# A Fourier layer with its two transforms in the other order, and adaLN between them, in a four-layer diffusion step

### Which function is being tuned?

```python
def rmsnorm(x, g):
    y = x * lax.rsqrt(jnp.mean(x * x, axis=-1, keepdims=True) + EPS)
    return y * g

def fourier_mix(x, w_out):                      # 640 tokens x 1024, in 8 groups of 128 features
    b, n, d = x.shape
    xg = x.astype(jnp.float32).reshape(b, n, FFT_GROUPS, d // FFT_GROUPS)
    f = jnp.fft.fft2(xg, axes=(1, 3), norm="ortho").real
    return f.reshape(b, n, d).astype(x.dtype) @ w_out
...
        m_ctx = modulation(c_ctx[None, :], mod_w[i], mod_b[i])      # silu(c) @ w + b, split in 6
        m_lat = modulation(c, mod_w[i], mod_b[i])
        hp = rmsnorm(xp, g4[0]) * (1.0 + m_ctx[1]) + m_ctx[0]       # 128 context tokens
        hs = rmsnorm(xs, g4[0]) * (1.0 + m_lat[1]) + m_lat[0]       # 512 latent tokens
        op = fourier_mix(hp, fft_w_out[j])
        os_ = fourier_mix(hs, fft_w_out[j])
```

### What does the change do?

`x` is loaded a second time, token-major, as `xt` (5 tiles of 128 tokens by 1024 features), ahead of the constants and of the feature-major `x`. The norm of a token is now the sum of a row: five ScalarE passes with an accumulated output, a root of 128 x 5, a reciprocal of 128 x 5 on VectorE, and five ScalarE passes that scale the rows. The transform over tokens comes first and takes `xt` as weights and the matrices `dlat` and `dctx` as moving data. Scale is applied by the ScalarE passes that empty the PSUM banks into `yfreq`; shift is the same for all tokens, so that it only adds to frequency 0, where a one-column pass has it as bias. The transform over features comes second and writes one PSUM tile for all groups, where two took turns. The slabs of scale and shift are read in pairs, so that groups 0 to 3 have theirs after 8 slabs and 4 to 7 after 16; 13 slabs instead of 16 come before the first group. The sums by a matrix of onesThe sums by a matrix of ones and the 8 modulated tiles fall away for this norm, and ScalarE issues 21 loads where it issued 16.

```diff
-M_FOURIER = (3, 3, 3, 2, 3, 2, 2, 0)
+M_EARLY = 13
+M_FOURIER = (3, 3, 3, 3, 3, 3, 3, 0)
...
+        xt = place("xt", [P, NW, D], at=acc_at)
...
+        def first_order(q):
+
+            return q % 2 * KD + q // 2 if q < M_FIRST else q
+
+        def freq_banks(g):
+
+            return (pu[:, 0, 0, :], pu[:, 0, 1, :]) if g % 2 else (st[:, 0, :], st[:, 1, :])
+
+        def freq_ctx(g, c):
+
+            return (pm, pt)[g % 2][:, c * CTX:(c + 1) * CTX]
...
-            def norm_sums(n_tiles=KD):
-                if norm[0]:
-                    pe.wait_ge(root_ready, norm[0])
-                for k in range(n_tiles):
-                    m = squares[0]
-                    pe.wait_ge(sq_ready, m + 1)
-                    for h in range(2):
-                        mm = pe.matmul(st[:, h, 0:HT], ones[:, :], sq[:, m % 2, h * HT:(h + 1) * HT],
-                                       start=(k == 0), stop=(k == n_tiles - 1))
-                    mm.then_inc(sq_summed, 1)
-                    squares[0] += 1
-                norm[0] += 1
-
             def fourier():
-                def over_features(g):
-                    pe.wait_ge(h_ready, h_tiles[0] + g + 1)
-                    if g:
-                        pe.wait_ge(yf_ready, g)
-                    for n in range(NW):
-                        o = (st[:, n // 2, (n % 2) * 256:(n % 2) * 256 + 256] if n < 4 else pm[:, 0:256])
-                        mm = pe.matmul(o, acc[:, g, n * P:(n + 1) * P], dfeat[:, :], start=True, stop=True,
+                def over_tokens(g):
+                    if g >= 2:
+                        pe.wait_ge(yf_ready, g - 1)
+                    for n in range(NL):
+                        if g == 0:
+                            pe.wait_ge(xn_ready, n + 1)
+                        for c in range(2):
+                            pe.matmul(freq_banks(g)[c], xt[:, n, g * P:(g + 1) * P], dlat[:, c, n, :],
+                                      start=(n == 0), stop=(n == NL - 1))
+                    if g == 0:
+                        pe.wait_ge(xn_ready, NW)
+                    for c in range(2):
+                        mm = pe.matmul(freq_ctx(g, c), xt[:, NL, g * P:(g + 1) * P], dctx[:, c, :], start=True, stop=True,
                                        skip_group_check=True)
                     mm.then_inc(yp_ready, 1)
-                def over_tokens(g):
+                def over_features(g):
                     pe.wait_ge(yf_ready, g + 1)
-                    t = tile[0]
-                    if t >= 2:
-                        pe.wait_ge(tile_read, t - 1)
-                    for n in range(NL):
-                        for c in range(2):
-                            pe.matmul(pu[:, t % 2, 0, :], yfeat[:, g % 2, n, c * P:(c + 1) * P], dlat[:, c, n, :],
-                                      start=(n + c == 0), stop=(n + c == NL))
+                    if g:
+                        pe.wait_ge(tile_read, g)
                     for c in range(2):
-                        mm = pe.matmul(pu[:, t % 2, 1, 0:CTX], yfeat[:, g % 2, NL, c * P:(c + 1) * P], dctx[:, c, :],
+                        pe.matmul(pu[:, 1, 0, :], dfeat[:, c * P:(c + 1) * P], yfreq[:, g % 2, c, 0:LAT],
+                                  start=(c == 0), stop=(c == 1))
+                    for c in range(2):
+                        mm = pe.matmul(pu[:, 1, 1, 0:CTX], dfeat[:, c * P:(c + 1) * P], yfreq[:, g % 2, c, LAT:T],
                                        start=(c == 0), stop=(c == 1))
                     mm.then_inc(tile_done, 1)
                     tile[0] += 1
-                over_features(0)
+                over_tokens(0)
                 for g in range(KD):
                     if g < KD - 1:
-                        over_features(g + 1)
-                    over_tokens(g)
+                        over_tokens(g + 1)
+                    over_features(g)
...
-            pe.wait_ge(consts_landed, 16 * 4)
-            pe.wait_ge(x_landed, 16 * (KD + n_consts))
-            norm_sums()
+            pe.wait_ge(consts_landed, 16 * n_consts)
...
                 def split_hi(g):
                     act.wait_ge(tile_done, tile[0] + g + 1)
                     for part, (p, q) in enumerate(SEG):
-                        op = act.activation(hs[:, g, 0, p:q], pu[:, (tile[0] + g) % 2, part, 0:q - p], ACT.Copy)
+                        op = act.activation(hs[:, g, 0, p:q], pu[:, 1, part, 0:q - p], ACT.Copy)
                     op.then_inc(fhi_ready, 1)
                 for g in range(KD):
                     act.wait_ge(yp_ready, g + 1)
                     if g >= 2:
                         act.wait_ge(tile_done, tile[0] + g - 1)
-                    for b in range(2):
-                        act.activation(yfeat[:, g % 2, 2 * b:2 * b + 2, :],
-                                       st[:, b, :].rearrange("p (n c) -> p n c", n=2), ACT.Copy)
-                    act.activation(yfeat[:, g % 2, 4, :], pm[:, 0:2 * P], ACT.Copy).then_inc(yf_ready, 1)
+                    act.wait_ge(h_ready, KD // 2 * (g // (KD // 2) + 1))
+                    y = yfreq[:, g % 2, :, :]
+                    lat, con = coef[:, 0, g, 0:1], coef[:, 0, g, 1:2]
+                    act.activation(y[:, 0, 0:1], freq_banks(g)[0][:, 0:1], ACT.Identity, scale=lat,
+                                   bias=first_shift[:, g, 0:1])
+                    act.activation(y[:, 0, 1:LAT], freq_banks(g)[0][:, 1:LAT], ACT.Copy, scale=lat)
+                    act.activation(y[:, 1, 0:LAT], freq_banks(g)[1], ACT.Copy, scale=lat)
+                    act.activation(y[:, 0, LAT:LAT + 1], freq_ctx(g, 0)[:, 0:1], ACT.Identity, scale=con,
+                                   bias=first_shift[:, g, 1:2])
+                    act.activation(y[:, 0, LAT + 1:T], freq_ctx(g, 0)[:, 1:CTX], ACT.Copy, scale=con)
+                    act.activation(y[:, 1, LAT:T], freq_ctx(g, 1), ACT.Copy, scale=con).then_inc(yf_ready, 1)
                     if g:
                         split_hi(g - 1)
                 split_hi(KD - 1)
...
+            for n in range(NW):
+                act.dma_start(xt[:, n, :], a["xt"][n]).then_inc(x_landed, 16)
+            for name, t in (("modb", modb), ("ng", ng), ("dfeat", dfeat), ("dlat", dlat), ("dctx", dctx), ("ones", ones),
+                            ("ident", ident)):
+                load(name, t, consts_landed)
             for k in range(KD):
-                act.dma_start(x[:, k, :], a["x"][k]).then_inc(x_landed, 16)
-            for name, t in (("modb", modb), ("ng", ng), ("ones", ones), ("ident", ident)):
-                load(name, t, consts_landed)
-            if 1 in layers:
-                load("cw", cw, x_landed)
-            if 0 in layers:
-                for name, t in (("dfeat", dfeat), ("dlat", dlat), ("dctx", dctx)):
-                    load(name, t, x_landed)
-            act.wait_ge(consts_landed, 16 * 4)
+                act.dma_start(x[:, k, :], a["x"][k]).then_inc(c_landed, 16)
+            load("cw", cw, c_landed)
+            act.wait_ge(x_landed, 16 * NW)
+            act.wait_ge(eps_made, 1)
+            for n in range(NW):
+                act.activation(st[:, :, :], xt[:, n, :].rearrange("p (b n) -> p b n", b=2), ACT.Square,
+                               accum_out=tstat[:, 0, n:n + 1])
+                act.drain()
+            act.activation(tstat[:, 1, 0:NW], tstat[:, 0, 0:NW], ACT.Sqrt, bias=eps[:, :], scale=1.0 / D
+                           ).then_inc(root_ready, 1)
+            act.wait_ge(root_read, 1)
+            for n in range(NW):
+                act.activation(xt[:, n, :], xt[:, n, :], ACT.Copy, scale=tstat[:, 2, n:n + 1]).then_inc(xn_ready, 1)
             high_part(0, None)
-            act.wait_ge(x_landed, 16 * (KD + n_consts))
-            act.wait_ge(eps_made, 1)
-            norm_squares(x, None, 0)
             act.wait_ge(silu_ready, 2)
             act.dma_start(silu_d, silu[:, :, :].rearrange("p g n -> p (g n)")).then_inc(silu_stored, 16)
...
-            def modulate(ca, cb):
-
-                take_root()
-                for k in range(KD):
-                    dve.tensor_tensor(ta[:, :], x[:, k, :], rstd[:, :], ALU.mult)
-                    dve.drain()
-                    for g, (p, q) in enumerate(SEG):
-                        op = dve.tensor_scalar(acc[:, k, p:q], ta[:, p:q], coef[:, ca, k, g:g + 1], coef[:, cb, k, g:g + 1],
-                                               ALU.mult, ALU.add)
-                    op.then_inc(h_ready, 1)
-                    dve.drain()
...
             def mod_first(q, vector):
-                col = bass.ds(q, 1)
+                col = bass.ds(first_order(q), 1)
...
+            def first_coefficients(b):
+
+                dve.drain()
+                g = slice(b * KD // 2, (b + 1) * KD // 2)
+                shape = [P, KD // 2, 2]
+                for part in range(2):
+                    c = slice(part * KD + g.start, part * KD + g.stop)
```

(75 more changed lines are left out.)

### What did one profiled run look like?

The page is one execution under the profiler, slowest core; times in us unless marked ns, Lnnn a source line. Parts: engine busy times, 40 slices in busy tenths (PEclk is TensorE's granted clock), DMA queues, the critical chain, the costliest instruction groups (busy, mean ns, idle before and its releaser), DMA issues.

```text
span 3815.6 us, 67631 instructions
## 1 busy us (share of the span) xinstructions
PE 3491.0 (91%) x25154; PEld 3226.8 (85%) x25154; DVE 2057.9 (54%) x3552; ACT 1321.9 (35%) x2261; POOL 1293.7 (34%) x577
## 2 busy tenths in 40 slices
PE   4899999999999988984399999999999899999998
PEld 2689999898899987973388888889999776899997
DVE  8552764574447458568767676444644554341113
ACT  2253223413432245366133332343224423442223
POOL 0255334545643345310500000354335310464334
PEclk9999999999999998976699999999999899999999
DMA  6434554433445433357111111244544310343223
GB/s 221 138 117 149 193 187 148 125 101 113 128 163 183 147 124 117 131 183 237 59 51 59 54 59 34 85 137 149 197 150 132 97 40 1 94 133 94 76 73 118
DMA packets 173380, 457.75 MB, mean 120 GB/s; under 512 B 56784, under 2 KB 66448, under 8 KB 172432
## 3 DMA queue, kind: packets, MB, share of 16 engines
q1 hardware_dynamic: 145408, 438.46, 35.5%
q10 hardware_dynamic: 27792, 16.83, 1.4%
HBM read 416.79 MB, written 38.44 MB: 119 GB/s over the span
## 4 chain that ended last, share of the span: by engine, by line
issue 73%; POOL 16%; PE 5%; POOLq 2%; ACT 1%; DMA 1%; DVE 1%; ACTq 0%; DVEq 0%; SPq 0%
POOL ws L692 16%; PE banks L765 2%; PE banks L770 1%; POOLq L728 1%; POOLq L723 1%; PE banks L786 1%; POOLq L700 0%; PE banks L1103 0%; PE banks L1073 0%; PE banks L1126 0%; PE banks L796 0%; DMA inv_a<-blk_d 0%; ACT bt L1997 0%; POOLq L691 0%; DMA wr<-in_w_slabs 0%
## 5 line engine op out<-in xcount | busy, mean ns | idle before, releaser
L692 POOL TENSOR_TENSOR ws<-wr,ws 128x1024 fp32r<-128x1024 f32 x509 | 1238.3, 2433 | 2348.1 <-ACT ws L1538 2347.7
L1538 ACT ACTIVATE ws<-wr 128x1024 fp32r<-128x1024 f32 x509 | 538.4, 1058 | 1083.6 <-PE banks L770 440.9
L765 PE MATMUL banks<-hs,ws 128*128 128x320 f32 x3712 | 564.3, 309 | 0.4 <-DVE hs L2667 0.4
L765 PEld LDWEIGHTS banks<-hs,ws 128*128 128x128 f32 x3712 | 549.2, 188 | 1.2 <-DVE hs L2667 0.9
L786 PE MATMUL banks<-hs,ws 128*128 128x320 f32 (+2 forms) x2624 | 446.3, 321 | 45.6 <-DVE hs L2312 14.3
L786 PEld LDWEIGHTS banks<-hs,ws 128*128 128x128 f32 x2624 | 405.2, 194 | 72.9 <-issue 23.3
L786 PE MATMUL banks<-fs,ws 128*128 128x320 f32 x2304 | 374.4, 312 | 15.8 <-DVE fs L3064 7.5
L2465 DVE SCALAR_TENSOR_TENSOR mjunk<-mr,banks 128x1024 f32<-128x1024 f32 x284 | 335.6, 1219 | 76.6 <-DMA mr<-in_m_slabs 52.6
L786 PEld LDWEIGHTS banks<-fs,ws 128*128 128x128 f32 x2304 | 344.0, 188 | 34.7 <-issue 12.2
L765 PE MATMUL banks<-fs,ws 128*128 128x320 f32 x2304 | 351.6, 310 | 0.0
L765 PEld LDWEIGHTS banks<-fs,ws 128*128 128x128 f32 x2304 | 342.1, 188 | 2.0 <-issue 2.0
(11 more groups left out here) (321 smaller groups left out, 4561.0 us busy)
## 6 DMA issues: line engine op xcount, KB each, us to landing
wr<-in_w_slabs SPq DMA_DIRECT2D x509, 512.0 KB, 3.5
mr<-in_m_slabs SPq DMA_DIRECT2D x167, 512.0 KB, 5.2
ar_d<-ar SPq DMA_DIRECT2D x16, 640.0 KB, 3.9
bk_d<-bt SPq DMA_DIRECT2D x16, 640.0 KB, 5.2
ar<-ar_d SPq DMA_DIRECT2D x16, 640.0 KB, 4.0
bk<-bk_d SPq DMA_DIRECT2D x16, 640.0 KB, 5.4
mx<-in_m_slabs SPq DMA_DIRECT2D x16, 512.0 KB, 6.6
rkv<-rkv_d SPq DMA_DIRECT2D x24, 320.0 KB, 5.1
```

The source lines that it names most:

```text
L692: pool.tensor_tensor(ws[s % 2][:, 1, :], wr[:, s % 2, :], ws[s % 2][:, 0, :].bitcast(F32), ALU.subtract).then_inc(lo_ready, 1)
L765: pe.matmul(pu[:, t % 2, h, 0:HT], ws[s % 2][:, 0, k * P:(k + 1) * P], src[:, k, part, h * HT:(h + 1) * HT], start=(k + part == 0), stop=F ...
L1538: act.activation(ws[s % 2][:, 0, :], wr[:, s % 2, :], ACT.Copy).then_inc(hi_ready, 1)
```

### How fast was the old version?

| | us |
|---|---|
| median of 3 runs | 3815.76 (3811.74 to 3816.80) |
| the profiled execution's own time | 3817.43 |
| its span | 3815.6 |
| PE busy | 3491.0 (91%) |
| DVE busy | 2057.9 (54%) |
| ACT busy | 1321.9 (35%) |
| POOL busy | 1293.7 (34%) |

### What happened to the run time?

About level: a run takes 0.39% less time than it did.

| | before | after |
|---|---|---|
| median, us | 3815.76 (3811.74 to 3821.64, 5 runs) | 3801.58 (3796.15 to 3803.24, 5 runs) |
| the profiled execution's own time | 3817.43 | 3796.15 |
| its span | 3815.6 | 3794.4 |

The ratio is 0.9961 with a 95% interval of 0.9946 to 0.9975: the medians are 14.18 us apart, and by this interval the gain is between 9.5 and 20.6 us, some 0.4% of the time by the medians. The two profiled executions lie 21 us apart, more than the medians; what follows is therefore read as positions in the first 160 us, and the total is taken from the medians. Ratios are formed from undisturbed runs alone: one of the six runs in the last experiment took 6892.38 us, and it stands in that experiment's median of 3803.53 (3803.43 without it) but not in its ratio.

What follows compares the result with a forecast made beforehand. The prediction took the time of TensorE's first transform as the bound: a start 10 to 13 us earlier, minus 3 to 4 given back, about 8.5 us gained, hence 3807 us, between 3799 and 3815.

Steps and rivals of the forecast that it cites:

- Bounded by the time at which TensorE gets its first transform: TensorE, first to last token transform: starts at 59.99 us, then works almost without a gap until 139.6, about 9.5 a group.
- 19 us from the squares to TensorE: sums, root, reciprocal, first tile: Kernel before, ahead of the first group: ScalarE begins squares at 41.0 us, TensorE begins 19 us later, after these four.
- ScalarE cannot compute before it has issued 21 loads; its queue takes a new load only when an old one has landed; free at 37 to 40: ScalarE's load issues before the norm: the 21st waits for the tenth, behind 2 MB of `dlat`, at about 37 to 40.
- A table load and root of 1.6 us, squares of 1.3 us, first row 1.1 us: ScalarE's new norm: five squares of about 1.3 us, table load and root 1.6, first scaled row 1.1, before TensorE starts.
- 10 to 13 us earlier: TensorE's start, ahead of the first group: at 47 to 50 us after the change, a win of 10 to 13 us.
- Given back: 3 to 4 us: Transforms: single PSUM tile delays the last feature transform about 2.5 us; no norm sums to raise TensorE's clock, about 1.
- The wait of 12.67 us before the projection stays: TensorE ahead of the output projection: the 12.67 us wait hangs on the end of the last group and stays.
- Slower, if VectorE comes late after its idle time: First groups: VectorE, idle after five slabs, late with coefficients and 13 slabs, holds them up 20 us: 3828 us; chance 0.05.

Runs made afterwards that it cites:

- the last experiment: The changed kernel as it is, measured once more beside the kernel before: 3803.53 us beside 3819.14, ratio 0.9954 (0.9939 to 0.9968).

### Why was the prediction right, and where its sum was off?

**The main cause.** From its first transform on, TensorE works almost without a gap up to the output projection; the change lets it start that transform 14.57 us earlier, at 45.42 us instead of 59.99. Before, two chains ended within about 2 us of each other: the root of the norm at 53.95 us, and the scale and shift, which VectorE makes from 16 slabs of `mod_w`, at 51.9. Behind both, one after the other, came a reciprocal of 128 x 640 (4.15 us) and the first modulated tile. The change shortened the first chain and its tail and took the second off the way, since only 5 slabs now precede a reciprocal of 0.19 us. The work from the first transform to the projection kept its length to 0.5 us: the projection was taken up 14.09 us earlier, and the median fell by 14.18 us, from 3815.76 to 3801.58 (15.6 us in a second set; by the intervals 9.5 to 20.6 and 12.2 to 23.3 us). That both parts were needed is shown by two runs. With all 16 slabs put back ahead of the reciprocal of the changed kernel, TensorE started at 53.76, so 8.3 of the 14.6 us were gone; the other 6.2 us are what the new norm and load order give alone. With the squares of the old kernel moved 13.6 us earlier, and the slabs left, the root came 9 us earlier, the first transform 2.2 us and the projection 0.1.

**"Bounded by the time at which TensorE gets its first transform": right.** The group of transforms costs the same in either order: one follows the other after 9.5 us, with 7.03 us for 512 tokens with both parts, 0.61 for the context, and 2.3 over features before, 1.88 and 0.61 after. Transforms took 79.62 us before and 80.10 after.

**"19 us from the squares to TensorE: sums, root, reciprocal, first tile": right, but half the story.** The prediction names these four and no price for the slabs, although with all 16 of them ahead of the reciprocal the new norm would have brought TensorE only 6.2 us. It took their absence for granted in its sum.

**"ScalarE cannot compute before it has issued 21 loads; its queue takes a new load only when an old one has landed; free at 37 to 40": right in kind.** ScalarE was free at 36.2 us, with 28.45 us of idle time that the profile puts down to issue and 18.51 us for the eight issues of the feature-major `x`. With those eight behind the norm, the squares started at 22.90, at the landing of the rows, and the kernel took 3790.3 us, 25.2 less than the kernel before beside it. The traces bear out that a load waits for one to land, though no run varied the number alone: the first nine issues took about 0.5 us each and those of `x` 2.3; the last issue ended at 36.1 us, just after the tenth load landed at 35.4 (10.34 + 25.1, its time from issue to landing); and with the eight issues moved behind the norm, where only four loads were still under way, the first three took 0.43 us each, and the last load behind them 1.53 again. The Trainium skill says in "DMA: Bandwidth & Descriptors", section "Issuing engines are not separate DMA queues", that DMAs issued by different engines run on the same 16 DMA engines, and that the sequencer's time for an issue is usually small relative to the DMA. The first part fits this trace, where both queues together moved 410 GB/s between 10 and 36 us. The second fits load by load, 2.3 us of issue for a median of 22.2 us from issue to landing of a load of `x`; but the issues follow one another, and together they held ScalarE for 28 us on the way to the first matmul.

**"A table load and root of 1.6 us, squares of 1.3 us, first row 1.1 us": right.** Measured 1.28 and 0.30, 1.22 from one square to the next, and 1.15. The Trainium skill gives 1283 ns for the table load itself ("ScalarE: Activation LUTs", section "What ACT_TABLE_LOAD costs"); the trace agrees, with 1.28 us.

**"10 to 13 us earlier": too small.** The start moved by 14.57 us. From ScalarE's first square to TensorE's start it was 9.2 us, as the prediction's terms add up to, but ScalarE was free 1 to 4 us sooner than thought, and the prediction put TensorE's start at 47 to 50 where its own terms give 46.2 to 49.2.

**"Given back: 3 to 4 us" was the term that missed.** The single PSUM tile did cost a wait ahead of the last feature transform, 1.87 us for the 2.5 forecast, and the first group ran 2.0 us slower than the next (9.05 us for 7.03) where 1 was forecast. These two make 3.9 us, as forecast. But the kernel before had its own slow beginning, which the change removes and which the prediction put at nothing: its first ten feature matmuls took 4.23 us where later ones take 2.32, and TensorE then waited 1.54 us for ScalarE, 3.45 us together. The net was 0.48 us (80.10 - 79.62). With 14.57 and 0.48 the sum gives 14.1, the measured gain; with 10 to 13 and 3 to 4 it gave 8.5. Both misses went the same way; the measured 3801.58 lay inside the range of 3799 to 3815 because the range was wide, and near its fast end.

**"The wait of 12.67 us before the projection stays": right.** It was 12.67 again. VectorE needs two more slabs before it can split the last tile, and it waited 9.09 us for the first of them. They are loaded only after ScalarE and GpSimd have converted weight slab 1, which ScalarE does when the last tile is copied: GpSimd was done at 129.7 us, the slabs were issued from 130.25 on, and VectorE had both reduced at 139.3.

**"Slower, if VectorE comes late after its idle time": did not happen, by 0.8 us.** It stood idle for 22.30 us, but the coefficients were ready at 54.2, before the first group's frequencies (54.9), and TensorE ran without a gap from 45.42 to 121.25.

**What stays open.** Three variants of the changed kernel, measured in one set, were 5 to 7 us faster against the kernel before than the position of their projection says; the clearest, in which the norm waits for every load, took up the projection 0.3 us earlier than the kernel before and was faster by 6.9 us (ratio 0.9983, interval 0.9974 to 0.9992). The changed kernel itself was 0.1 and 1.5 us better than its projection says, in two sets whose intervals would allow 5 us as well. A part can lie at the norm ahead of the first MLP: there the granted clock was 0.51 in the one profiled execution of the kernel before and 1.00 in both of the changed kernel, and the work behind it came another 2.3 us earlier. Whether that is the change or one execution's luck is not shown. So the earlier start is the main cause, and a further gain of some us behind it is not excluded.

### What carries over to other kernels?

Ask of the first matmul which chains must end before it, and by how much the second one trails the first. Here it was 2 us: the new norm with the slabs left in the way brought 6.2 us, an earlier start of the old norm's chain with the slabs left 2.2, and both parts together 14.6. Loads that an engine issues itself ahead of its computing are part of that chain; issue only those that the first work needs, and the others behind it, which here was worth another 6.9 us at the start of the transforms and 6.1 at the projection. When counting what a new order gives back, count also the slow beginning that the old order had and loses.

### What did the runs show of the hardware?

A reciprocal on VectorE took 4.15 us for 128 x 640 and 0.19 us for 128 x 5, against 0.82 us for a product of 128 x 640; putting tokens on the partitions makes this step of the norm nearly free.

The first matmuls after an idle time of TensorE were slow. After, the first 128 x 512 matmuls took 1127 ns each, those from 47 to 49 us 991 ns, and from 51 us on 592 ns. The windows of the profile show a granted clock of 1.00 there, but they show 1.00 as well from 0 to 45 us, where TensorE ran nothing: the trace's record of the clock begins only at 49.3 us, where the pace rises. So these rows do not show slow matmuls at full clock. In the kernel before the record covers such a stretch: the norm sums ended at 53.1 us, the granted clock was 0.96 between 55 and 57 us and 0.50, the level of 1.2 GHz, between 57 and 59 and between 60 and 62, and the ten feature matmuls that started at 59.99 took 4.23 us, for 2.32 later at 1.00.

ScalarE's own queue took the first nine loads at about 0.5 us each; after that, with ten or eleven loads under way, an issue took about 2.3 us, and ScalarE computed nothing meanwhile.

A ScalarE pass with an accumulated output took 1.22 us from one to the next: 1.03 us for the pass and 0.19 us for reading the accumulator.
